# Sample attention of a two-layer decode step: cache pages in plain float32, four column groups, sixteen partial sums

## The edit

Phase 6 works on the pages as they arrive, in plain float32.

- The split is gone: `page_high`, POOL's subtraction and `csp`, and the split of queries and weights. `pgc` and `pgp` have four buffers; gather n waits for the values of page n-4.
- Each page is transposed once: 16 latent and 4 rotary transposes (L1945), in five groups of four over a ring of four banks. ACT copies three groups of 128x512, DVE two.
- Queries stand in 32 columns, 8 of them filled. Scores are one product: for each of `GRP` = 4 groups of 256 tokens, the output goes to PSUM partitions 32g to 32g+31, which is the group of 32 array columns that the stationary operand takes. Per page 8 matmuls of 256 columns (L1957) and 8 of 128 (L1961), all into one bank, 128 partitions by 256.
- Maximum and exponential run over 128x256. Two 128x128 transposes (L1970) turn the weights; 8 matmuls of 256 columns (L1980) sum the values, again in four column groups, so that each page leaves four partial results and each sequence 16 (`NPART`).
- Four stores a page in place of one. `oin` is 64x4128, and DVE joins 16 results with 16 dependent instructions in place of 4.
- `wuv` and the first four panels of `OUT1` are loaded at the start of phase 6.
- In the mLSTM loop POOL copies the last decay column to `dlast` (a 128x4 instruction, L706) ahead of the mask, and `chunk_loads(n)` waits for POOL's reads of chunk n-2, not for its state. `dlast(n)` waits for the state of chunk n-2.
- ACT's `sh_s` becomes a fourth count of `sg_exp`.

In the diff the pieces stand in this order: constants, SP, POOL, the page loop of ACT, that of DVE, then PE with its page transposes, scores, values and page loop, and last DVE's joining of the partial sums.

```diff
-PAGES = 2
-SPAGES = 4
+PAGES = 4
+GRP = 4
+NPART = NQ * GRP
...
             def chunk_loads(n, s):
-                wait(sp, "ml_state", n - 1)
+                wait(sp, "ml_qw", n - 1)
+                wait(sp, "ml_last", n - 1)
...
+            sp.dma_start(wuv, a["w_uv"].rearrange("(k p) h d -> p k (h d)", p=P)).then_inc(sem("cst_in"), 16)
+            for n in range(OUT1, OUT1 + SLOTS):
+                load_panel(sp, n)
+            for n in range(NS * NQ):
+                b, q = divmod(n, NQ)
+                sp.wait_ge(sem("sa_o"), n + 1)
+                for g in range(GRP):
+                    sp.dma_start(sample_d[b, :, GRP * q + g, :], o2[n % 2][32 * g:32 * g + HA, :])\
+                      .then_inc(sem(f"so_out{n % 2}"), 16)
...
             def decays(n, s, i):
                 pool.wait_ge(sem(f"bc_in{s}"), i * 16 + 16)
+                wait(pool, "ml_state", n - 1)
+                pool.tensor_tensor(dlast[s], bc[s][:, :, 1, CH - 1], ones[:, 0:H], ALU.mult).then_inc(sem("ml_last"), 1)
                 wait(pool, "ml_num", n - 1)
...
             def gather(n):
                 if n >= PAGES:
-                    pool.wait_ge(sem("sa_pl"), 2 * (n - PAGES + 1))
-                    pool.wait_ge(sem("sa_t"), 5 * (n - PAGES) + 3)
+                    pool.wait_ge(sem("sa_pv"), n - PAGES + 1)
...
+            for n in range(2, NS * NQ):
+                gather(n)
...
+            for n in range(NS * NQ):
+                if n % NQ == 0:
+                    queries(n // NQ)
+                transposed(n, 0)
+                transposed(n, 2)
+                transposed(n, 4)
+                if n >= 1:
+                    weights(n - 1)
...
+            for n in range(NS * NQ + 2):
+                if n < NS * NQ:
+                    transposed(n, 1)
+                if n >= 2:
+                    weights_transposed(n - 2)
+                if n < NS * NQ:
+                    transposed(n, 3)
+                if 1 <= n <= NS * NQ:
+                    maxima(n - 1)
+                if n >= 2:
+                    result(n - 2)
...
+            def page_transposes(n, parts):
+                u = n % PAGES
+                pe.wait_ge(sem(f"pg_in{u}"), 32 * (n // PAGES + 1))
+                keys = pgc[u].rearrange("p (j d) -> p j d", j=RUN)
+                for i in parts:
+                    t = 5 * n + i
+                    if t >= 4:
+                        copied(t - 4)
+                    for k in range(4):
+                        src = pgp[u][:, k * P:(k + 1) * P] if i == 4 else keys[:, 4 * (i % 2) + k, i // 2 * P:(i // 2 + 1) * P]
+                        mm = pe.transpose(bank[t % 4][:, k * P:(k + 1) * P], src, ident)
+                    mm.then_inc(sem("sa_t"), 1)
...
+                for r in range(2):
+                    for g in range(GRP):
+                        pe.matmul(out[32 * g:32 * g + 32, 0:2 * P], qz[c][:, r, :], cT[n % 2][:, r, g * 2 * P:(g + 1) * 2 * P],
+                                  start=(r == 0), stop=False)
+                for odd in range(2):
+                    for g in range(GRP):
+                        mm = pe.matmul(out[32 * g:32 * g + 32, odd * P:(odd + 1) * P], qpz[c][:, odd, :],
+                                       pT[n % 2][:, g * P:(g + 1) * P], start=False, stop=(odd == 1))
...
+                for j in range(2):
+                    for g in range(GRP):
+                        mm = pe.matmul(bank[7][32 * g:32 * g + 32, 0:KVR], eT[n % 2][:, j, 32 * g:32 * g + 32],
+                                       values[:, 2 * g + j, :], start=(j == 0), stop=(j == 1))
...
+            for n in range(NS * NQ + 2):
+                if n < NS * NQ:
+                    page_transposes(n, (0, 1, 2))
+                if n >= 2:
+                    weight_transposes(n - 2)
+                if n < NS * NQ:
+                    page_transposes(n, (3, 4))
+                if 1 <= n <= NS * NQ:
+                    page_scores(n - 1)
+                if n >= 2:
+                    page_values(n - 2)
...
-            for q in range(NQ):
+            for q in range(NPART):
                 step(dve.scalar_tensor_tensor(out=oacc, in0=oin[:, q, 0:KVR], scalar=wq_[:, q:q + 1], in1=oacc,
                                               op0=ALU.mult, op1=ALU.add))
```

More of the change, by code:

```diff
@@ L211, in build @@
         svp = tm(HC)
+        dlast = [tm(H) for _ in range(2)]
         shn = tm(H, NS)
@@ L1054, in weights_high, with queries @@
[L1054 to L1061, removed]
+            def queries(b):
+                c = b % 2
+                if b >= 2:
+                    act.wait_ge(sem("sa_ss"), NQ * (b - 1))
+                act.copy(qz[c][:, :, 0:HA], qlat[:, :, :, b])
@@ L2016, in page_scores, with copied @@
-            def page_scores(n, u, s):
-                pe.wait_ge(sem("sa_cv"), n * 5 + (3 + 2 * s))
-                if s == 0:
-                    wait(pe, "sa_e", n)
-                q, qp = qb[u // NQ % 2], qpb[u // NQ % 2]
-                out = bank[5 + s][0:HA, :]
-                passes = ((0, 0), (1, 0), (0, 1))
-                for r in range(2):
-                    for c, (a_, b_) in enumerate(passes):
-                        pe.matmul(out, q[:, r, a_, :], cT[s][:, r, b_, :], start=(r == 0 and c == 0), stop=False)
+            def copied(t):
+                n, i = divmod(t, 5)
+                if i % 2 == 0:
+                    pe.wait_ge(sem("sa_cs"), 3 * n + i // 2 + 1)
+                else:
+                    pe.wait_ge(sem("sa_cv"), 2 * n + i // 2 + 1)
@@ L2026, in page_scores @@
                 for odd in range(2):
-                    for c, (a_, b_) in enumerate(passes):
-                        mm = pe.matmul(out[:, odd * 2 * P:(odd + 1) * 2 * P], qp[:, odd, a_, :],
-                                       pT[u % 2][:, b_, 2 * s * P:(2 * s + 2) * P], start=False, stop=(odd == 1 and c == 2))
+                    for g in range(GRP):
+                        mm = pe.matmul(out[32 * g:32 * g + 32, odd * P:(odd + 1) * P], qpz[c][:, odd, :],
+                                       pT[n % 2][:, g * P:(g + 1) * P], start=False, stop=(odd == 1))
@@ L2030, in page_scores, with weight_transposes @@
                 mm.then_inc(sem("sa_ss"), 1)
[L2032 removed]
+            def weight_transposes(n):
                 pe.wait_ge(sem("sa_e"), n + 1)
[L2034 to L2042 removed]
+                if n >= 1:
+                    pe.wait_ge(sem("sa_el"), n)
+                for j in range(2):
+                    mm = pe.transpose(bank[6][:, j * P:(j + 1) * P], er[n % 2][:, j * P:(j + 1) * P], ident)
@@ L2043, in weight_transposes, with page_values @@
                 mm.then_inc(sem("sa_et"), 1)
-            def page_values(n, u):
+            def page_values(n):
                 pe.wait_ge(sem("sa_el"), n + 1)
-                e, c = e2[u % 2], csp[u % SPAGES]
-                for j in range(RUN):
-                    for a_, b_ in ((0, 0), (1, 0), (0, 1)):
-                        mm = pe.matmul(bank[7][0:HA, 0:KVR], e[:, a_, j, :], c[:, b_, j, :],
-                                       start=(j == 0 and a_ + b_ == 0), stop=(j == RUN - 1 and b_ == 1))
-                mm.then_inc(sem("sa_pv"), 1)
```

286 lines of the change are left out of this document (77 added, 209 removed).

## The computation

```python
def mla_attend(q_lat, q_pe, keys_c, keys_pe, q_pos, k_pos):
    s = (einsum('bthr,bsr->bhts', q_lat, keys_c) + einsum('bthd,bsd->bhts', q_pe, keys_pe)) * MLA_SCALE
    s = where(k_pos[None, :] <= q_pos[:, None], s, -inf)
    return einsum('bhts,bsr->bthr', softmax(s, axis=-1), keys_c)

past_c  = cache_c[page_table].reshape(b, 4096, 256)     # latents: keys and values
past_pe = cache_pe[page_table].reshape(b, 4096, 64)     # rotated keys
keys_c, keys_pe = concatenate([past_c, ckv_f], axis=1), concatenate([past_pe, kpe], axis=1)
o = mla_attend(q_lat, q_pe, keys_c, keys_pe, pos, arange(4097))
heads = einsum('bthr,rhd->bthd', o, w_uv)
```

## Baseline

| what | us |
|---|---|
| median of 3 runs | 3138.18 |
| lowest, highest of the 3 | 3137.7, 3143.28 |
| the profiled execution | 3150.71 |
| its span, first to last instruction | 3148.8 |
| phase 6 and what follows it to the first matmul of `OUT1`, in that span | 1913.8 to 2304.7 |
| mLSTM loop, in that span | about 346 to 481 |

### Its profile

One profiled execution on the slowest core, in us unless ns is written; L12 is line 12 of the kernel. 1 busy time (PEld: TensorE's weight loads), 2 busy tenths in 40 slices (PEclk: granted clock), 3 DMA queues, 4 the chain that ended last, 5 costly groups with the idle time before them and its releaser, 6 DMA issues.

```text
span 3148.8 us, 43159 instructions
## 1 busy us (share of the span) xinstructions
PE 2950.4 (94%) x16921; PEld 2512.2 (80%) x16921; DVE 1080.9 (34%) x2056; ACT 712.8 (23%) x1427; POOL 940.4 (30%) x488
## 2 busy tenths in 40 slices
PE   7999448999999999996999998999989999999999
PEld 4666335799999999994556555777689999999999
DVE  4111342432222222452422334555436222222224
ACT  2000442111111000211323324555422001111103
POOL 2300120233333333230000004666353333333331
PEclk9999769999999999998989989999989999999999
DMA  3111341211111111111000002333231111111111
GB/s 100 34 40 39 79 89 36 62 46 47 47 47 47 47 47 47 47 31 50 17 17 5 12 0 85 119 118 120 78 84 41 48 48 47 47 47 42 45 39 54
DMA packets 190654, 164.71 MB, mean 52 GB/s; under 512 B 15188, under 2 KB 181622, under 8 KB 186333
## 3 DMA queue, kind: packets, MB, share of 16 engines
q1 hardware_dynamic: 180229, 120.03, 13.4%
q0 software_dynamic: 7584, 41.98, 3.8%
q10 hardware_dynamic: 2752, 1.47, 0.2%
HBM read 155.08 MB, written 8.58 MB: 52 GB/s over the span
## 4 chain that ended last, share of the span: by engine, by line
PE 89%; DVE 4%; issue 2%; DMA 2%; ACT 1%; POOL 1%; SPq 0%; ACTq 0%; DVEq 0%; POOLq 0%
PE psum L1824 23%; PE psum L1840 22%; PE psum L487 17%; PE psum L1866 5%; PE psum L2025 3%; PE psum L2050 3%; PE psum L1959 3%; PE psum L2006 3%; PE psum L1958 2%; PE psum L1978 2%; PE psum L2028 1%; PE psum L1968 1%; DMA G<-decay_scratch 1%; PE psum L2013 0%; PE psum L2042 0%
## 5 line engine op out<-in xcount | busy, mean ns | idle before, releaser
L1824 PE MATMUL psum<-Gr,Mr 128*128 128x344 f32 x1536 | 368.1, 321 | 0.0
L1840 PE MATMUL psum<-Zr 128*128 128x344 f32 x2304 | 365.9, 320 | 1.2 <-DVE x L1403 1.2
L1840 PE MATMUL psum<-Zr,Mr 128*128 128x344 f32 x2304 | 365.7, 320 | 0.0
L1824 PE MATMUL psum<-Gr,Zr 128*128 128x344 f32 x1536 | 365.4, 320 | 0.0
L1840 PEld LDWEIGHTS psum<-Zr 128*128 128x128 f32 x2304 | 363.4, 188 | 1.5 <-DVE x L1403 1.5
L1840 PEld LDWEIGHTS psum<-Zr,Mr 128*128 128x128 f32 x2304 | 363.5, 188 | 0.0
L937 ACT ACTIVATE Zr<-M 128x344 fp32r<-128x344 f32 x192 | 94.4, 492 | 1182.0 <-DVE M L1391 1182.0
L1403 DVE TENSOR_TENSOR x<-psum,x 128x344 f32<-128x344 f32 x384 | 197.8, 516 | 472.5 <-PE psum L1840 472.5
L736 POOL TENSOR_TENSOR Zr<-W,ones 128x1024 fp32r<-128x1024 f32 x75 | 145.8, 1943 | 549.8 <-PE psum L1840 232.9
L487 PE MATMUL psum<-G,W 128*128 128x344 f32 (+1 forms) x1008 | 294.5, 455 | 8.6 <-DVE G L368 6.5
L736 POOL TENSOR_TENSOR Mr<-W,ones 128x1024 fp32r<-128x1024 f32 x68 | 131.6, 1936 | 571.3 <-PE psum L1824 217.5
(11 more groups left out here) (333 smaller groups left out, 3907.5 us busy)
## 6 DMA issues: line engine op xcount, KB each, us to landing
W<-in_w_up SPq DMA_DIRECT2D x64, 512.0 KB, 4.0
W<-in_w_down SPq DMA_DIRECT2D x64, 512.0 KB, 3.4
W<-in_w_in SPq DMA_DIRECT2D x26, 512.0 KB, 3.9
W<-in_w_out SPq DMA_DIRECT2D x16, 512.0 KB, 3.6
Z<-in_x_prompt SPq DMA_DIRECT2D x8, 512.0 KB, 6.7
G<-decay_scratch SPq DMA_DIRECT2D x8, 512.0 KB, 7.6
M<-kq_scratch SPq DMA_DIRECT2D x8, 512.0 KB, 8.9
out_y_p<-Z SPq DMA_DIRECT2D x8, 512.0 KB
```

The lines of the kernel that those rows point to most:

```text
L1824: mm = pe.matmul(bank[v % DBANKS][:, 0:TB], w[:, k, :], r[:, k, blk(b)], start=(k == 0 and c == 0), stop=(k == KD - 1 and c == 2))
L1840: mm = pe.matmul(bank[v % DBANKS][:, 0:TB], w[:, k, :], r[:, k, blk(b)], start=(k == 0 and c == 0), stop=(k == KH - 1 and c == 2))
```

## Forecast, written ahead of the run

PE's instruction stream was taken to bound the page loop, with the gather next. Pages -172.2, tail +7.0 and mLSTM -3.4 sum to -168.6 us, from 3138.2 to 2970; own range 2950 to 2990, stated range 2942 to 3025.

## On the chip

The kernel now needs 4.5% less time.

The changed kernel takes 3000.86 us (median of 4 runs, 2990.18 to 3008.62), the kernel before 3140.06 us on the same chip (4 runs, 3137.70 to 3143.28). The ratio is 0.9554, with a 95% interval from 0.9522 to 0.9585. The forecast was 2970, with a range of 2942 to 3025. The sign and the stated range held, but not the forecast's own range of 2950 to 2990; of the 168.6 us forecast as saved, about 140 came. The profiled execution took 3008.62 us (span 3006.8) against 3150.7 before.

A forecast was written before the change was run, and what follows sets the result against it.

The forecast's parts named there:

- The sign: Whole kernel: the change makes it faster, chance 0.95; slower 0.04.
- groups in turns: Rival, page loop: the four column groups take turns, 7.4 us of PE a page, 3017 us in all; chance 0.16.
- slower gather: Rival, page loop: stores and two gathers in flight add 2.5 us to a gather, 3007 us in all; chance 0.07.
- the clock: Rival, page loop: PE's clock falls, half the steps run at 1.2 GHz, 3040 us in all; chance 0.11.
- What bounds the kernel before: Page loop before the change: PE's instruction stream is the limit, 10.84 us a page, busy 344 of 348 us.
- W: PE's work for one changed page: 5.4 us, with ends of 4.4 and 7.4, against 10.84 before.
- the narrow matmuls: Scores and values of a changed page on PE: 2.4 us, about half price by overlap of column groups.
- the turns: PE, page loop: two switches a page between full transposes and narrow matmuls cost 0.4 us in all.
- G: Page loop: gathering a page into a freed buffer, from first instruction to noticed landing, takes 6.3 us.
- The start: First page steps of phase 6: stage begins at 1913.8, page 2's gather takes 10 us, step 2 ends at 1929.4.
- Tail: After the pages: 12 more dependent DVE instructions add 6.1 us, three more store issues 0.9; together +7.0.
- mLSTM: mLSTM loop: earlier first decay load saves 4.9 us, POOL's extra instruction costs 1.5; together -3.4.

The follow-up runs named there:

- one_group: Changed kernel with all four column groups writing partitions 0 to 31, so narrow matmuls go through one group one after the other: 3153.82 us, ratio 1.003.
- again: The changed kernel run once more, unaltered, as the base of its group: 2991.06 us, ratio 0.9492.
- filler3: Changed kernel plus three unused float32 matmuls of 256 columns ahead of every even page step from the fifth on: 2984.01 us, ratio 0.9482.
- filler_t: Changed kernel plus twelve unused float32 transposes ahead of every even page step from the fifth on: 2985.14 us, ratio 0.9493.
- pages5: Changed kernel with five page buffers in place of four: 2950.54 us, ratio 0.9351.
- best: Changed kernel plus fifth page buffer, ACT's copies for pages 0 and 1 before its query wait, and most sums read back early: 2950.54 us, ratio 0.9397.
- pages6: Changed kernel with six page buffers in place of four: 2949.17 us, ratio 0.9369.
- late_loads: Changed kernel with wuv and the first four panels loaded after the sums are read back, as before the change: 3004.12 us, ratio 0.9534.

## Looking back

### Why the prediction held, and where it was off

**The range: partly luck.** The time lies 31 us above the forecast and inside the stated range only because that range reached up to 3025. Its upper end was drawn for groups in turns (3017) and a slower gather (3007); the first could not have given such a time, as `one_group` shows below, and the loss that did come, the clock, was priced at 3040, outside.

**What bounds the kernel before, and the sign: right.** PE's stream was the limit, and its work for a page halved, 10.84 to 4.85 us. (I put DVE, ACT and POOL at half or less; by the earlier trace rows they were busy for 50, 54 and 59%, which changes nothing. By the rows of order the page before has 92 matmuls and transposes, not 93.)

**W, forecast 5.4, measured 4.85: right size, wrong working.** Transposes cost 1.46 + 0.22 + 0.87 = 2.55 us (2.53 forecast), the narrow matmuls 2.30 (2.4 forecast), the turns nothing (0.4 forecast). The price of the narrow matmuls was right by luck: two errors cancelled. I read the earlier trace rows as 0.223 us for a float32 matmul of 256 columns and half price in four groups. It is 0.45 us, in two records, and a quarter of that in four groups. The earlier trace rows already held it: 48 records for 24 matmuls of 8 columns is two records each. The rival with groups in turns was therefore mispriced too: it would not have given 7.4 us a page and 3017, but 11.32 and a kernel no faster than before, as `one_group` showed. My chance of 0.16 for it stood on a time that it could not have.

**G, forecast 6.3, measured 6.8: nearly right.** In pairs without a fall of the clock the step that waits takes 6.5 to 6.9 us, so G is about 6.8. With W at 4.85 a pair is 11.65 (forecast 11.7), and many pairs of the three profiled executions show it. Some gathers land later (the transfer took 5.0 to 5.5 us in most, up to 6.73 in `again` and 7.16 in `filler3`); by the line through the table, 13 pairs without any fall take 157 us, 12.1 a pair.

**The clock: this is the step that failed.** It was a rival with a chance of 0.11, priced at half of all steps cold. It came true in a milder form. PE waits 2.0 us every second page, not 0.9, since it was faster than I thought, and the clock fell in up to eleven of thirteen pairs at 1.9 us each. Over 13 pairs the profiled execution is 177.3 - 152.1 = 25.2 us above the forecast: 11 x 1.9 = 20.9 of it is the clock, some 4 are the later gathers. The argument on record against it, that the loop before held 1.00 with many transposes, was true but beside the point: that loop hardly waited (3.75 us in 348, at most 1.3 at a time). The transposes were not the cause, as `filler_t` and `pages5` show; the waits were.

**The start: 2.9 us short, and wrong in cause.** I had step 2 end 15.6 us after the stage begins (1929.4 - 1913.8), set by gather 2; it ends after 18.5 (1908.46 to 1926.93). The chain shows the load of the shuffled queries (5.44 us), which holds ACT and so PE's copies. First values of page 0 come 17.4 us after the first issue.

**Tail, forecast +7.0, measured +8.8.** The sixteen additions at 0.49 and the four stores are as forecast. The read-back, which I set equal to wuv's 5.49, takes 7.75: the term of the sum was short by 2.3.

**mLSTM, forecast -3.4, measured -5.3.** The first load left the chain as forecast, and POOL's extra instruction takes 0.20 us (0.25 forecast). The later loads take longer (10.74 us for one, 7.62 before), since they are issued earlier and wait in the transfer; the one shown still lands 1.5 us sooner (385.07, 386.54 before).

**The sum.** -172.2 became -143.9, a miss of 28.3, of which 25.2 lies in the 13 pairs and 2.9 at the start; +7.0 became +8.8, -3.4 became -5.3; the median followed, from 2970 to 3001.

### What to carry to other kernels

When PE's work for a step shrinks, price first the turnaround of the buffers that feed it: if free-to-full time is longer than the steps it can hide behind, one more buffer can be worth more than a further saving on PE. Here it gave another 40 to 50 us. And a short wait of PE that comes back again and again can cost twice: here 2.0 us in every second step cost its own length and, in 4 to 11 of 13 pairs, another 1.7 to 1.9 us through the clock.

Narrow stationary operands in float32 paid only in separate column groups, and there almost fully: 3.8 times for four groups. Count records against the matmuls in the code before taking a duration as the price of one matmul.

Loads for a later stage that are put ahead of a queue's stores are not free just because no engine waits for their data: they hold the queue (16.2 us in `best`, 19.4 in `pages6`). Whether that costs anything depends on how soon the first stores are needed; with four buffers it cost nothing.

### What the runs showed of the hardware that I had not expected

A float32 matmul of 256 columns shows as two records of about 0.22 us, wide or narrow (seven wide ones took 3.22 us), and a float32 transpose of 128 columns as one of 0.11.

The prompt attention, which no edit here touches, takes one of two times: 406.0 us (kernel before, changed kernel, `late_loads`, the first `pages5`) or 394.6 to 394.9 us (the other ten profiles). The windows of it, of the changed kernel and of `again`:

```profile
1492.00:1898.00 406.00, 396.85 (x1438) 234.74 (x1436) 136.47 (x322) 123.92 (x305) 0.00 (x0) 0.93 0.04 10
```
```profile
1491.00:1886.00 395.00, 385.99 (x1436) 229.45 (x1436) 136.32 (x323) 123.62 (x305) 0.00 (x0) 0.96 0.04 10
```

Its mean granted clock is 0.93 or 0.96. These 11.3 us would be half or more of the spread between executions of one kernel (3134 to 3156 for the kernel before), and are the reason why stages and not totals are compared above. What decides between the two is open.
